# Stick-breaking attention: the diagonal masked by GpSimd after the sigmoids, not by products on TensorE

**Profiler page.** One profiled execution on the slowest core, in us unless ns is written; L12 is line 12 of the kernel. 1 busy time (PEld: TensorE's weight loads), 2 busy tenths in 40 slices (PEclk: granted clock), 3 DMA queues, 4 the chain that ended last, 5 costly groups with the idle time before them and its releaser, 6 DMA issues. The chain is left out here.

```text
span 2202.9 us, 32326 instructions
## 1 busy us (share of the span) xinstructions
PE 2123.0 (96%) x13672; PEld 1701.6 (77%) x13672; DVE 1094.2 (50%) x1658; ACT 820.5 (37%) x1324; POOL 66.0 (3%) x69
## 2 busy tenths in 40 slices
PE   8989999999999899999999999999998899999999
PEld 6757678888888898667789976669796678888887
DVE  4444765777733366344355644444436544444422
ACT  4324554444422373222433532226435433222211
POOL 0011320000000000000000000000000000000000
PEclk9999999999999999999999999999999999999999
DMA  4331002323233321111224211103220233322232
GB/s 170 106 105 48 1 30 86 96 96 96 96 96 96 106 87 58 39 39 41 95 87 127 77 48 42 47 30 115 88 68 1 87 123 96 93 92 93 96 96 95
DMA packets 51423, 175.65 MB, mean 80 GB/s; under 512 B 6480, under 2 KB 10960, under 8 KB 50640
## 3 DMA queue, kind: packets, MB, share of 16 engines
q1 hardware_dynamic: 51280, 173.59, 24.2%
HBM read 164.07 MB, written 8.45 MB: 78 GB/s over the span
## 5 line engine op out<-in xcount | busy, mean ns | idle before, releaser
L280 PE MATMUL ps<-nx_hi,whi 128*128 128x512 f32 (+3 forms) x1696 | 574.3, 339 | 13.1 <-PEq L2185 6.3
L281 PE MATMUL ps<-nx_lo,whi 128*128 128x512 f32 (+3 forms) x1696 | 571.5, 337 | 0.0
L282 PE MATMUL ps<-nx_hi,wlo 128*128 128x512 f32 (+3 forms) x1696 | 570.5, 336 | 0.0
L266 ACT ACTIVATE whi<-raw 128x1024 fp32r<-128x1024 f32 x282 | 297.4, 1055 | 589.3 <-PE ps L282 532.9
L275 DVE TENSOR_TENSOR wlo<-raw,whi 128x1024 fp32r<-128x1024 f32 x282 | 344.5, 1222 | 259.4 <-ACT whi L266 258.9
L280 PEld LDWEIGHTS ps<-nx_hi,whi 128*128 128x128 f32 x1696 | 321.4, 189 | 57.4 <-DVE wlo L275 7.2
L282 PEld LDWEIGHTS ps<-nx_hi,wlo 128*128 128x128 f32 x1696 | 321.5, 190 | 33.6
L281 PEld LDWEIGHTS ps<-nx_lo,whi 128*128 128x128 f32 x1696 | 321.1, 189 | 34.0
L280 PE MATMUL ps<-mixer_out,whi 128*128 128x512 f32 x384 | 153.7, 400 | 5.8 <-PEq L2812 3.8
L282 PE MATMUL ps<-mixer_out,wlo 128*128 128x512 f32 x384 | 152.9, 398 | 0.0
L281 PE MATMUL ps<-mixer_out,whi 128*128 128x512 f32 x384 | 152.8, 398 | 0.0
(11 more groups left out here) (447 smaller groups left out, 2808.8 us busy)
## 6 DMA issues: line engine op xcount, KB each, us to landing
raw<-stream_dram SPq DMA_DIRECT2D x285, 512.0 KB, 3.5
arena<-keys_dram SPq DMA_DIRECT2D x1, 2112.0 KB, 8.5
h_sb<-x_dram SPq DMA_DIRECT2D x4, 512.0 KB, 6.6
mixer_floats<-cmp_w_k_dram SPq DMA_DIRECT2D x8, 256.0 KB, 4.0
mixer_floats<-cmp_w_v_dram SPq DMA_DIRECT2D x8, 256.0 KB, 4.3
h_dram<-h_sb SPq DMA_DIRECT2D x1, 2048.0 KB, 8.3
gate_dram<-arena SPq DMA_DIRECT2D x1, 2048.0 KB, 8.3
keys_dram<-h_sb SPq DMA_DIRECT2D x1, 2048.0 KB, 9.3
```

The lines of the kernel that those rows point to most:

```text
L266: act.activation(K.whi[:, n % HL], K.raw[:, n % RAW], ACT.Copy).then_inc(K.s_hi, 1)
L280: pe.matmul(out, whi, xhi, start=start, stop=False, skip_group_check=skip)
L281: pe.matmul(out, whi, xlo, start=False, stop=False, skip_group_check=skip)
L282: return pe.matmul(out, wlo, xhi, start=False, stop=stop, skip_group_check=skip)
```

**Old kernel.**

| what | before |
|---|---|
| measured time, median of 3 | 2207.55 us (2207.32 to 2212.09) |
| the profiled execution's own time | 2204.82 us |
| span of the profile | 2202.9 us |
| PE busy | 2123.0 us (96%) |
| DVE busy | 1094.2 us (50%) |
| ACT busy | 820.5 us (37%) |
| POOL busy | 66.0 us (3%) |

**Computes.**

```python
z = jnp.einsum('bhqd,bhkd->bhqk', q_blk, kh) * scale
visible = key_pos[None, :] < q_pos[:, None]
log_keep = jnp.where(visible, jax.nn.log_sigmoid(-z), 0.0)
log_w = jax.nn.log_sigmoid(z) + lax.cumsum(log_keep, axis=3, reverse=True) - log_keep
w = jnp.where(visible, jnp.exp(log_w), 0.0)
return jnp.einsum('bhqk,bhkd->bhqd', w, vh)
```

**Change tried.** The mask products are dropped, but for the one that writes the two separator columns. After the sigmoids GpSimd multiplies the diagonal block of keep and of beta in one operation by a matrix of 0 and 1 (twice for the group that holds two diagonals), and the scan waits for that. The scan's second operand, before 0 there, holds 1 on the invisible part of the diagonal block, so that the state becomes 1; GpSimd makes it at the start.

```diff
+    parts["sb_see"] = (row > col) * 1.0
...
-    keep, beta = mixed(K, 0, 2, T2), mixed(K, 2 * T2, 2, T2)
+    both = mixed(K, 0, 2, 2, T2)
+    keep, beta = both[:, :, 0], both[:, :, 1]
...
-                    pe.matmul(out[:, c:e], q, kT[:, h, c:e], start=start, stop=False, skip_group_check=True)
-                if h == 0 and a == 3:
-                    pe.wait_ge(z["masks"], 2)
-                for c, e in ((n - P, min(n, SEQ)), (SEQ, n + extra)) if n > SEQ else ((n - P, n + extra),):
-                    mm = pe.matmul(out[:, c:e], seen, unit[:, c - n + P:e - n + P], start=False, stop=True, skip_group_check=True)
+                    mm = pe.matmul(out[:, c:e], q, kT[:, h, c:e], start=start, stop=True, skip_group_check=True)
+                if extra:
+                    if h == 0:
+                        pe.wait_ge(z["masks"], 2)
+                    mm = pe.matmul(out[:, n:n + extra], seen, unit, start=False, stop=True, skip_group_check=True)
...
-                dve.wait_ge(z["factors"], n + 1)
+                dve.wait_ge(z["kept"], n + 1)
...
-                                                             (sep if i == 2 else none)[:, 0:e][:, ::-1], 1.0, ALU.mult, ALU.add))
+                                                             (sep[:, 0:e] if i == 2 else none[:, T2 - e:T2])[:, ::-1], 1.0, ALU.mult, ALU.add))
...
-            pool.memset(none, 0.0)
+            K.pool_chain.link(pool, pool.memset(none, 0.0))
             K.pool_chain.link(pool, pool.memset(sep, 0.0))
+            for at in ((none, T2 - P), (sep, SEP - P), (sep, SEP + 2 + META)):
+                pool.tensor_scalar(at[0][:, at[1]:at[1] + P], cst(K, "sb_see"), -1.0, 1.0, ALU.mult, ALU.add)
             pool.memset(sep[:, SEP:SEP + 2], 1.0)
             for i in range(3):
                 last = pool.memset(left[:, i, WIDTH[i]:WIDTH[i] + 1], 1.0)
             last.then_inc(z["set"], 1)
             pool.memset(wT, 0.0).then_inc(z["set"], 1)
+            for n in range(3 * SB_H):
+                at, tiles = ((T2 - P, 1), (T2 - 2 * P, 1), (SEP - P, 2))[n % 3]
+                pool.wait_ge(z["factors"], n + 1)
+                for t in range(tiles):
+                    own = both[:, n % 2, :, at + t * (META + P + 2):][:, :, 0:P]
+                    last = pool.tensor_tensor(own, own, bc(cst(K, "sb_see"), [P, 2, P], 1), ALU.mult)
+                last.then_inc(z["kept"], 1)
```

More of the change, by code:

```diff
@@ L2488, in stick_breaking @@
 def stick_breaking(K, qT, kT, v):
-    z = named_sems(K, "set", "masks", "scores", "factors", "w", "turned", "wt_a", "wt_b", "wt_c", "pv", "o")
+    z = named_sems(K, "set", "masks", "scores", "factors", "kept", "w", "turned", "wt_a", "wt_b", "wt_c", "pv", "o")
     SEP = META + 2 * P
@@ L2502, in stick_breaking @@
     w, left = shaped(K.nx_f[:, 0, 0:6 * 532], (6, 532)), shaped(K.nx_f[:, 1, 0:3 * 532], (3, 532))
-    seen, unit = region(K, A_END + 128, P, dt=F32R), region(K, A_END + 256, P + 2, dt=F32R)
+    seen, unit = region(K, A_END + 128, P, dt=F32R), region(K, A_END + 256, 2, dt=F32R)
     flat = K.ps[:].rearrange("p a b -> p (a b)")
@@ L2596, in _ @@
             act.preload_act_table_set("sigmoid_and_others")
-            act.activation(seen, cst(K, "sb_mask"), ACT.Copy)
-            act.activation(unit[:, 0:P], cst(K, "ident"), ACT.Copy).then_inc(z["masks"], 1)
-            act.activation(unit[:, P:P + 2], cst(K, "ident")[:, P - 1:P].to_broadcast([P, 2]), ACT.Copy, scale=-1.0).then_inc(z["masks"], 1)
+            act.activation(seen, cst(K, "sb_mask"), ACT.Copy).then_inc(z["masks"], 1)
+            act.activation(unit, cst(K, "ident")[:, P - 1:P].to_broadcast([P, 2]), ACT.Copy, scale=-1.0).then_inc(z["masks"], 1)
             for i in range(3):
```

**Outcome.** Run time stayed within half a per cent, up by 0.29%.

The changed kernel takes 2213.8 us, median of 22 runs (2209.25 to 2218.77), against 2208.28 us for the kernel before in the same sessions (22 runs). The ratio is 1.0029, 95% interval 1.0021 to 1.0036, so it is 6.4 us slower (4.6 to 8.0); the medians alone differ by 5.5 us. The profiled execution took 2213.06 us, its span is 2211.2 us.

What follows compares the result with a forecast made beforehand. A head's length was taken to be set by a ring of products, turns and copies. Late start 5.4 us, plus 1.2 for the third row block, minus 1.5 for masks, gave +5.1 us: 2212.7 us, range 2208.5 to 2217.

Steps and rivals of the forecast that it cites:

- The first scan starts late: Start of the stage: first masked factors wait behind GpSimd's 4.37 us clearing of wT, so the scan starts 5.4 us later.
- nothing later gives this back: After the late start: the lost time is not recovered, since every following turn needs these weights.
- counted at 1.2 us: At the start: third row block, with two GpSimd products behind a buffer that frees late, adds about 1.2 us.
- Three of four mask products are hidden: In each head: three mask products fill time in which TensorE would wait for a copy anyway.
- The gain of 1.5 us: First row block's mask, ahead of the values product: 0.22 us saved a head, 1.5 us in about seven heads.
- The rival by which all four count: On TensorE: all mask products count, 0.8 us a head, 5.8 in all; late start partly absorbed; about 2206 us.
- In the steady heads the added delays should fit, though barely: Between sigmoids and scan: GpSimd products of about 0.65 us, four a head, fit as VectorE waits 1.40 us before its copy.

**Why the prediction was right, and where its sum was off.**

The change was forecast to make the kernel 5.1 us slower, at 2212.7 us; it measured 2213.8 us, 6.4 us slower by the ratio of 1.0029. The main cause is the one forecast: GpSimd's first product stands in its queue behind a clearing of 4.36 us, and the first scan starts 5.44 us later. But a cost of about 1.2 us was missing, TensorE's clock was not in the sum, and the gain was put too high. All three made the sum too low: ahead of its end the stage grew by 8.04 us. A shorter end, which was not foreseen and is not shown to come from the change, brings the traced growth to 6.65 us. So that the sum came within 1.3 us of the measured time is in part luck.

In what follows a turn is TensorE's transposes of one group of rows, the first copy is VectorE's first copy of a turn out of PSUM, the end piece is the stretch from the last head's first turn to the next stage, and the pipeline fills until the second head's first turn.

- **The first scan starts late: right, and the main cause.** The forecast was that GpSimd, working in order, reaches its first product only behind the clearing of the 5120 columns of wT, so that the first scan starts 5.4 us later. In the trace the clearing ended at 1671.62 and the first product began at 1671.58 (spans on GpSimd are rough), and the scan came 8.99 us after the stage's first product in place of 3.55: 5.44 us later. The delay by itself (5.50 us), put into the kernel before with its masks on TensorE, made that kernel 0.26% slower (ratio 1.0026, 1.0015 to 1.0036), which the intervals do not tell from the whole 0.29%. In its trace the stage was 4.53 us longer ahead of the end piece; nearly all the rest, 0.95 us, came back where TensorE's clock was higher than in the kernel before, so "nothing later gives this back" held but for that. Clearing only the 128 columns that need it, in 0.20 us in place of 4.36, brought the scan 4.16 us forward and halved the changed kernel's loss (ratio 1.0015, 1.0007 to 1.0024). So the late start is worth half of the loss or more; the runs do not fix the share closer.
- **GpSimd's products while the pipeline fills: counted at 1.2 us, measured 2.53.** This is the term that was mis-sized. The forecast counted one wait, that of the first head's third group of rows for its two GpSimd products; it measured 1.21 us. But from the first scan to the first copy the changed kernel takes 9.44 us in place of 6.91, whether the clearing is short or long, and the other half was not counted: VectorE becomes slower while GpSimd reads. The first scan took 1.69 us in place of 1.26, the product of 418 columns 0.94 in place of 0.59, that of 528 columns 1.15 in place of 0.71; together 1.2 us. With the clearing short and GpSimd's products left out of the first head alone, this stretch took 7.97 us: 1.47 of the 2.53 us go with the first head, and 1.06 stay with the second head's first group of rows, which is worked ahead of the first copy. That kernel was as fast as the one before the change (ratio 0.9997, 0.9987 to 1.0006). So the products cost while the pipeline fills, where no head runs ahead to cover them.
- **Three of four mask products are hidden: right. The gain of 1.5 us: too high, 0.84 us.** The forecast was that TensorE waits for copies in every head, so that only the mask product just ahead of the values products costs time: 0.22 us in about seven heads. With the mask products left out and nothing in their place a head fell from 7.50 to 7.27 us, as forecast. The rival by which all four count (about 0.8 us a head, 5.8 us in all) falls with this, as a head would have taken 6.7 us. But only five heads have their full length, not seven (the first is the fill, and towards the end no scores of a further head remain to be made), and the changed kernel keeps the 7.27 us only in three of them.
- **"In the steady heads the added delays should fit, though barely": wrong in every second head,** by 0.15 us: two of the five take 7.42 us (1696.95 to 1704.37). In the others VectorE's copy starts 0.56 to 0.58 us after the second turn began, as soon as that turn is done; in these two it starts 0.70 or 0.71 us after it, right behind VectorE's own work, and the turn behind it is late by as much. The GpSimd product was taken at 0.65 us and took 0.84 on average, and VectorE's products of 400 and 418 columns went from 576 and 595 ns to 877 and 854. Over the six heads the relief of TensorE still outweighs this: 43.76 us in place of 44.60.
- **TensorE's clock was not in the sum.** TensorE waited 6.70 us for the first weights and then worked at 0.50 of its clock from 1672 to 1688, where the kernel before was at 0.79 and then 1.00. The piece from the first copy to the second head's first turn grew by 0.91 us; the values products in it took 3.92 us in place of 2.80. The end piece was 1.39 us shorter, as TensorE held the upper level there and in the kernel before did not. But it took 7.97 to 10.73 us over the six traces with no order by what was changed, so these 1.39 us are not shown to come from the change.

The pieces sum to the stage: 5.44 + 2.53 + 0.91 - 0.84 = 8.04 us, and 6.65 with the end piece. By the runs it is 6.4 us, with an interval of 4.6 to 8.0 that holds 6.65 and ends where 8.04 lies. One execution of each kernel was traced, so the nearness of 6.65 to 6.4 proves nothing.

**What to carry to other kernels.**

When work moves to an engine that seemed idle, look at what already stands in that engine's queue at the moment the new work is first needed; a clearing that delayed nothing before becomes the head of the chain, and shortening it or putting it elsewhere has to be part of the move. Judge a new link in a pipeline twice: in the steady part, against the slack of the engine that waits for it, and while the pipeline fills, where nothing covers it. And count a mask product on a busy TensorE by whether it lies in the chain of steps that sets a head's length, not by TensorE's busy share: here one of four did.

**What the runs showed of the hardware.**

VectorE slows beside GpSimd by what both of them read. The product of 400 columns, two inputs in SBUF, went from 576 to 877 ns on average where a GpSimd product with two inputs in SBUF ran beside it, and the copy out of PSUM stayed at 552 ns (557 before). In the kernel before, the first scan (1665.49 to 1666.75) ran wholly beside GpSimd's clearing of wT (1664.86 to 1669.23) and took 1.26 us, the same as the mean of all eight (1257 ns): a GpSimd operation that only writes cost it nothing. This is what the Trainium skill states on the page "SBUF — State Buffer", section "Who interferes with whom": a VectorE instruction with two SBUF inputs contends with a GpSimd instruction that reads SBUF, and not with one that only writes. The trace agrees on both halves. In this trace the one that began second paid, as two cases show. The first scan began at 1672.41, behind a GpSimd product of 1672.26 to 1672.98, and took 0.43 us longer. The scan of 418 columns began at 1677.56, ahead of a GpSimd product that began at 1677.63; it took 1.03 us, as before (1022 ns on average), and the GpSimd product took 1.48 us, the longest of the 32, whose median is 0.80.
